# Hybrid encoder block on eight cores: loads of the prologue tied to TensorE's progress

**Profile.** How to read it: one execution, slowest core, us unless ns; L and a number is a source line. 1 busy time by engine, 2 the same in 40 slices (tenths; PEclk the granted TensorE clock), 3 DMA queues, 4 the chain that set the end, 5 groups by cost and what they waited for, 6 DMA issues and landing times.

```text
span 537.6 us, 7516 instructions; the slowest of 8 cores (502.2 to 537.6 us)
## 1 busy us (share of the span) xinstructions
PE 520.5 (97%) x2979; PEld 467.3 (87%) x2979; DVE 315.4 (59%) x478; ACT 271.6 (51%) x447; POOL 22.2 (4%) x34
## 2 busy tenths in 40 slices
PE   4999999999999999999999998999999999999997
PEld 4998999898998988889898887888888888888885
DVE  3858322888565287966666467776465455546513
ACT  5576334566355263666578527654444525435411
POOL 4100000000000004000000100000000000000000
PEclk9888888888888999999999999888888888888999
DMA  7972353020200202020007957427536734843102
GB/s 219 334 246 79 109 174 110 1 79 0 79 2 0 79 2 78 2 79 0 1 2 225 279 168 229 157 81 232 171 115 185 215 121 134 234 147 117 51 0 79
DMA packets 12082, 62.07 MB, mean 115 GB/s; under 512 B 1424, under 2 KB 2704, under 8 KB 5392
## 3 DMA queue, kind: packets, MB, share of 16 engines
q1 hardware_dynamic: 12048, 61.59, 37.4%
HBM read 60.54 MB, written 1.05 MB: 115 GB/s over the span
## 4 chain that ended last, share of the span: by engine, by line
issue 55%; PE 38%; POOLq 3%; DMA 1%; DVE 1%; SPq 1%; POOL 0%; ACT 0%; DVEq 0%
PE misc L1140 13%; PE misc L1141 6%; PE st_bank L1140 4%; PE pj L881 4%; PE pj L882 4%; PE pj L883 4%; POOLq L619 3%; PE st_bank L1141 2%; DMA x_raw<-x_first 1%; DVE x_mid L1450 1%; SPq L567 0%; POOL x_sq L629 0%; SPq L578 0%; PE misc L1127 0%; POOL rs L621 0%
## 5 line engine op out<-in xcount | busy, mean ns | idle before, releaser
L1174 DVE TENSOR_TENSOR w_lo<-w_raw,w_hi 128x2048 fp32r<-128x2048 f32 x44 | 99.6, 2291 | 44.3 <-ACT w_hi L670 44.2
L881 PE MATMUL pj<-x_hi,w_hi 128*128 128x256 f32 x320 | 96.4, 301 | 7.8 <-DVE w_lo L1188 7.8
L1140 PE MATMUL misc<-h_lo_hi,w_hi 128*128 128x512 f32 x264 | 103.3, 429 | 0.0
L882 PE MATMUL pj<-x_lo,w_hi 128*128 128x256 f32 x320 | 94.9, 297 | 0.0
L883 PE MATMUL pj<-x_hi,w_lo 128*128 128x256 f32 x320 | 94.9, 296 | 0.0
L670 ACT ACTIVATE w_hi<-w_raw 128x2048 fp32r<-128x2048 f32 x44 | 82.4, 1903 | 10.6 <-DMA w_raw<-w 10.4
L1141 PE MATMUL misc<-h_lo_hi,w_lo 128*128 128x256 f32 x264 | 78.6, 298 | 0.0
L881 PEld LDWEIGHTS pj<-x_hi,w_hi 128*128 128x128 f32 x320 | 67.0, 209 | 8.6 <-issue 8.1
L881 PE MATMUL pj<-w_hi,x_hi 128*128 128x512 f32 (+1 forms) x168 | 68.1, 406 | 0.0
L882 PEld LDWEIGHTS pj<-x_lo,w_hi 128*128 128x128 f32 x320 | 67.0, 209 | 0.0
L883 PEld LDWEIGHTS pj<-x_hi,w_lo 128*128 128x128 f32 x320 | 67.0, 209 | 0.0
(11 more groups left out here) (195 smaller groups left out, 746.3 us busy)
## 6 DMA issues: line engine op xcount, KB each, us to landing
w_raw<-w SPq DMA_DIRECT2D x44, 1024.0 KB, 6.6
x_raw<-xT SPq DMA_DIRECT2D x7, 1024.0 KB, 5.9
w_raw<-w_first SPq DMA_DIRECT2D x16, 256.0 KB, 8.8
x_mid<-x_own SPq DMA_DIRECT2D x1, 1024.0 KB, 6.2
y<-x_mid SPq DMA_DIRECT2D x4, 256.0 KB, 2.6
x_raw<-x_first SPq DMA_DIRECT2D x3, 256.0 KB, 7.1
n2w<-n2w SPq DMA_DIRECT2D x1, 512.0 KB, 7.2
x_raw<-x_first SPq DMA_DIRECT2D x2, 128.0 KB, 3.2
```

The lines of the kernel that those rows point to most:

```text
L881: pe.matmul(to, still[0], moving[0], start=start, stop=False, skip_group_check=True)
L882: pe.matmul(to, still[0], moving[1], start=False, stop=False, skip_group_check=True)
L1140: pe.matmul(to[:], still_hi, h2_both[:, :, k, :], start=(k == 0), stop=False, skip_group_check=True)
L1174: dve.tensor_tensor(w_lo[s][:], w_raw[s][:], w_hi[s][:].bitcast(F32), ALU.subtract).then_inc(w_ready, 1)
```

**Old kernel.**

| what | value |
|---|---|
| median of 3 runs | 540.39 us (540.37 to 541.14) |
| the profiled execution's own time | 540.27 us |
| its span on the slowest core | 537.6 us (the cores: 502.2 to 537.6) |
| TensorE matmuls busy | 520.5 us, 97% of the span |
| VectorE, ScalarE, GpSimd busy | 315.4, 271.6, 22.2 us |
| HBM read over the span | 60.54 MB |

**Task.**

```python
def reference(x, w_in, w_out, norm1_w, norm2_w, q_norm_w, k_norm_w, attn_sinks, hgrn_lb_logits, hgrn_gnorm_w, w_gate_up, w_down):
    lower_bounds = jnp.cumsum(jax.nn.softmax(hgrn_lb_logits.astype(jnp.float32), axis=0), axis=0)
    for layer in range(DEPTH):
        h = _rmsnorm(x, norm1_w[layer])
        proj = h @ w_in[layer]
        qa, ka, va, qb, fb, ib, gb = jnp.split(proj, SPLIT_POINTS, axis=-1)
        ya = _swa_sink_attention(qa, ka, va, q_norm_w[layer], k_norm_w[layer], attn_sinks[layer])
        yb = _hgrn2(qb, fb, ib, gb, lower_bounds[layer], hgrn_gnorm_w[layer])
        x = x + (jnp.concatenate([ya, yb], axis=-1) @ w_out[layer]).astype(x.dtype)
        h = _rmsnorm(x, norm2_w[layer])
        gate, up = jnp.split(h @ w_gate_up[layer], 2, axis=-1)
        x = x + ((jax.nn.silu(gate) * up) @ w_down[layer]).astype(x.dtype)
    return x
```

**Change tried.** A new semaphore, `first_part_used`, is raised by TensorE at the end of the matmuls on a part of F0 to I1. Part p (0 to 15) of the weights is issued when the count has reached p - 7, for p of 8 and more; KV, the next x, QA0, QA1 and Q0 are issued at counts of 8, 10, 11, 13 and 16. The last part of F1 and of I1 raises `pj_full` instead and is not counted, and the two token halves of I1 run one after the other and count separately. The count is thus 7 at the end of F, 11 at the end of I0, 14 when the first half of I1 is done and 17 at the end.

```diff
+PARTS_AHEAD = 8
+CHUNK_AFTER = {"KV": 8, "QA0": 11, "QA1": 13, "Q0": 16}
+X1_AFTER = 10
...
             if before is not None:
                 wait_released(before)
+            elif name in CHUNK_AFTER:
+                sp.wait_ge(first_part_used, CHUNK_AFTER[name])
...
         def load_part(name, k):
+            part = KH * FIRST.index(name) + k
+            if part >= PARTS_AHEAD:
+                sp.wait_ge(first_part_used, part - PARTS_AHEAD + 1)
             sp.dma_start(w_raw[SLOT[name]][:, PART[k]], dram["w_first"][FIRST.index(name), k]).then_inc(first_w_loaded[name][k], 16)
...
                     elif r == 2:
                         sp.wait_ge(pj_full, proj_done("G", 0))
+                    else:
+                        sp.wait_ge(first_part_used, X1_AFTER)
                     sp.dma_start(x_raw[s][:], dram["xT"][r - 1]).then_inc(x_loaded[s], 16)
...
                             if half == 1 and h == heads[-1] and k == KH - 1:
                                 last.then_inc(pj_full, 1)
+                            elif g == groups[-1] and h == heads[-1]:
+                                last.then_inc(first_part_used, 1)
```

More of the change, by code:

```diff
@@ L481, in build_in @@
     first_w_loaded = {name: [sem(f"{name}_part{k}_loaded") for k in range(KH)] for name in FIRST}
-    first_w_hi_ready, first_w_ready = sem("first_w_hi_ready"), sem("first_w_ready")
+    first_w_hi_ready, first_w_ready, first_part_used = sem("first_w_hi_ready"), sem("first_w_ready"), sem("first_part_used")
     x_loaded = [sem(f"x_loaded{s}") for s in range(2)]
```

**Effect.** The edit cost 0.64% of the run time.

| | kernel before | changed kernel |
|---|---|---|
| median (5 runs each) | 540.39 us (540.12 to 542.29) | 543.62 us (542.6 to 544.95) |
| ratio to before | | 1.0064, 95% interval 1.0035 to 1.0093 |
| profiled execution, its span | 540.27 us, 537.6 us | 542.6 us, 540.4 us |
| TensorE matmuls busy | 520.5 us | 521.5 us |

The changed kernel is slower: by 0.64% as a ratio, by 3.2 us between the medians. In some executions one die runs at a lower clock and the time is longer; the ratios leave these out, so they are not the quotients of the medians. At 0.88 to 0.89 the cores before spanned 537.2 to 537.6 us and those after 539.3 to 540.4 us in the profiled executions.

What follows compares the result with a forecast made beforehand. The prediction took TensorE to bound the slowest core, with that core's clock setting the rest. With 0 us removed from the path and 0 us added, the sum stayed at 540.4 us, range 535.5 to 543.

Steps and rivals of the forecast that it cites:

- TensorE bounds the slowest core, and the first wait stays: First 80 us: TensorE waits once, 7.8 us for the first split weight part; the change cannot shorten it.
- Parts 8 to 14 land in time for I: During F, until 21.2 us: counts 1 to 7 come between about 10 and 20 us, early enough for these parts.
- KV lands near 27.5 us: After count 8, estimated at 23 us: part 15 and KV, 1.25 MB at 347 GB/s, take some 4 us.
- The issue was put at 23 us: End of the first I part: count 8, for which part 15 and KV wait, was estimated at 23 us.
- the transfer was put at 4 us for 1.25 MB: Loads of part 15 and KV together: some 4 us at 347 GB/s.
- KV is fully split near 32 us, so there are 2 us of margin: Before the KV product: KV split near 32 us, I ending at 34 us, so TensorE does not wait.
- The end of I, reckoned at 34 us: End of the I matmuls: estimated at 34 us, from 12 us of matmuls at the 0.81 clock.
- the slower case: Before KV and QA: KV or QA0 lands late, TensorE stands 3 us, 543.4 us; chance 0.27 of over 0.2% slower.
- Thinner traffic could keep the clock up: While F runs: less DMA traffic leaves slow cores at full speed longer, about 536 us; chance 0.30 of over 0.2% faster.

**Why the prediction was wrong.**

The main cause of the slowdown of 3.2 us: KV, the first whole chunk of weights, lands 5.3 us later (32.0 us against 26.7), TensorE stands 2.3 us in front of the KV product, and its clock then falls to half speed, which costs another 1.3 us. With KV alone issued early and all else held, the cores spanned 0.7 us more than in the kernel before at the same mean clock; with only the parts held and no count on any chunk, 4.0 us more. So it is the holding of the last parts that does it. SyncE issues in one order, and KV goes out behind part 15, which waits until TensorE has used the first part of I; KV then took 7.0 to 7.9 us to land. The late issue alone is not enough: with the parts issued freely and only the whole chunks held, KV went out as late, at 23.0 to 24.9 us, but took 4.7 to 5.9 us; no core waited over 0.6 us ahead of its product, and the cores spanned 1.1 us more.

The prediction was 540.4 us, in a range of 535.5 to 543; 543.62 us were measured. Point by point:

- **TensorE bounds the slowest core, and the first wait stays:** right, 7.7 us against 7.8.
- **Parts 8 to 14 land in time for I:** right. No core of the changed kernel waits within I, and I's last matmul starts 0.20 us later.
- **KV lands near 27.5 us:** this step failed first. The issue was put at 23 us and came at 24.3; the transfer was put at 4 us for 1.25 MB, at the 347 GB/s of a full queue, and KV alone took 7.7 us. The rate of a full queue was used for the last transfers of a nearly empty one: with the next x held until KV had landed it still took 7.7 us, and the engines moved 156 to 180 GB/s in the last 4 us of it. With no part ahead of it KV took 4.7 to 5.9 us, and on one core some 1.5 us of this passed before anything moved. The Trainium skill, "DMA: Bandwidth & Descriptors", section "Anatomy of one DMA — SWDGE (gpsimd) path", gives a fit for one transfer issued by GpSimd, about 2 us fixed plus the bytes at 436 GB/s. By it 1 MB would take, as an estimate, 4.4 us; KV, issued by SyncE, took 4.7 us at the least, and 7.7 us behind a part on the slowest core.
- **KV is fully split near 32 us, so there are 2 us of margin:** the two splits took 4.2 us, about as reckoned, but one term was left out. F's scaling, 1.51 us on VectorE, comes behind KV's split in that engine's order and must free the PSUM banks that KV's product writes. TensorE waited for that and not for the weights. Landing at 32.0, two splits and the scaling give 37.7 us; KV's product started at 37.83. Even before the change the scaling ended only about 1 us ahead of KV's product, at 34.23 and 35.18 us. The end of I, reckoned at 34 us, came at 35.5, which made the wait shorter by as much.
- **The loss in the slower case, 3 us of standing and 543.4 us:** standing in front of KV was named, as the less likely case. That its sum comes so near 543.62 us is partly luck: the standing was 2.3 us on the slowest core, none of it for QA0, and 1.3 us at half speed, a term not reckoned, made up the rest.
- **Thinner traffic could keep the clock up:** not borne out. From 20 to 30 us traffic fell from 347 to 177 GB/s, and four of the eight cores stood at 0.81 in that stretch in either kernel.

Not settled: why a transfer of 1 MB behind one part takes some 2 us longer than one into empty engines; and whether the other held loads cost the 0.7 us that are left with KV early. A kernel with F's scaling ahead of KV's split was not tried.

**What to carry to other kernels.**

Before a load is held back, follow it to the engine that needs it, through every in-order queue on the way: the issuing queue, where a held transfer also holds all behind it, and the compute queues, where other work stands between the landing and the use. Reckon a lone transfer by the issue-to-landing time of one like it, not by the rate of a full queue. Where TensorE runs without a gap, a new wait is to be priced with the slow clock that may follow it: here 1.3 us behind a wait of 2.3, and some 3 us behind one of 3.9.

**What the runs showed of the hardware.**

After most waits of 2 us and more TensorE's granted clock fell to 0.50 (1.2 GHz): between 20 and 60 us of the profiled executions, 31 of 38 such waits were followed by a stretch at 0.50. Seven, of 2.4 to 3.0 us, were not (with the next x held until KV had landed, one core waited 2.8 us and stayed at 1.00 from 38 to 44 us). Of shorter waits, one of 1.9 us and one of 1.5 us were followed by it, others of 1.5 to 1.9 us were not. On some cores the clock fell only when TensorE worked again: on one, work resumed at 37.83 us and the clock fell at about 39.4. The Trainium skill, "TensorE: Matmul & The Clock Gate", section "What's actually happening", says that an idle array falls back to half clock until activity releases it; most of these waits agree, with the delay just told.

A second level, 0.81, came and went by pairs of cores. In the kernel before, core 5 stood at it from about 17 to 178 us and from 336 to 495 us; from 20 to 30 us cores 0 and 1 had 0.81 and cores 2 and 3, of the same die, 1.00. The Trainium skill, "TensorE: Matmul & The Clock Gate", section "Seeing it yourself", tells of a peak-current limiter that takes the whole die to 13/16 of full clock once a third core begins dense matmuls. The level agrees (0.81), but here two pairs of one die differ, and the measurement decides. This level sets the kernel's time far more than the change does: a core that never fell to it spanned 502.4 us, one that kept it long 537.6 us.
